# The head of a two-layer encoder trunk: first weight chunk in two halves, x transposed between the first multiplications, ScalarE's table loaded at the start

## The chip, the cores and the metric

The kernel runs on one core of a Trainium2 chip, with nothing on the other cores. The metric is the time of one execution on the device in microseconds, lower is better. A core has a matrix engine (TensorE, PE in the profile, with its weight loads as PEld), VectorE (DVE), ScalarE (ACT), GpSimd (POOL) and SyncE (SP), which here only starts transfers. Each engine works through its own instructions in order. What orders them against each other are semaphores: an instruction waits until a semaphore has reached a value. A wait holds back everything behind it on the same engine.

## The reference

Two layers over 256 tokens of width 2048. What matters here is how a layer begins: x is normed by its root mean square and a gain, and multiplied with one wide projection.

```python
def rms_norm(x, gain):
    x32 = x.astype(jnp.float32)
    y = x32 * lax.rsqrt(jnp.mean(x32 * x32, axis=-1, keepdims=True) + NORM_EPS)
    return (y * gain.astype(jnp.float32)).astype(x.dtype)
...
    for l in range(DEPTH):
        h = rms_norm(x, attn_norm[l])
        z = h @ w_in[l]
        z_cq, z_ckv, z_kr, z_q, z_k, z_v, z_a, z_g = split_cols(z, IN_SPLITS)
        a_out = mla_mixer(z_cq, z_ckv, z_kr, cos, sin, cq_norm[l], w_uq[l], ckv_norm[l], w_ukv[l],
                          q_norm[l], k_norm[l])
        a_out = rms_norm(a_out, mla_out_norm[l])
        g_out = gla_mixer(z_q, z_k, z_v, z_a, z_g, w_gate[l], b_gate[l], gla_out_norm[l])
        x = x + jnp.concatenate([a_out, g_out], axis=-1) @ w_out[l]
        h = rms_norm(x, ffn_norm[l])
        u = causal_dwconv(h @ w_up[l], conv_w[l], conv_b[l])
        gate, up = u[..., :D_FF], u[..., D_FF:]
        x = x + (jax.nn.silu(gate) * up) @ w_down[l]
```

The change touches only what happens before and during the first product of layer 0: x times the 512 columns z_cq of w_in.

## The kernel before

All products are made in two parts of a float32 number. Every weight chunk (2048 words per partition, 1 MB; called chunk 0, 1, 2, ... here) is brought by one transfer into one of three slots of `raw`. ScalarE rounds it into `hi` (`split` in its block, L514), VectorE takes the rest into `lo` (`split` in its block, L828), and TensorE makes three matmuls for each pair of tiles: hi by hi, hi by lo, lo by hi (`tokens_pass`, L1307 to L1309). `take` is TensorE's wait for a chunk's `lo`. x is treated the same way: TensorE transposes a block of x, four tiles of 128 columns for both halves of the tokens, in 8 transposes (`turn_x`, L1348), ScalarE multiplies with the gain and rounds into the first half of `hx` (`x_high`, L532, 4 instructions), VectorE makes the rest (`x_low`, L837, 4 instructions). x has four blocks, which are called x0 to x3 here; chunk q of the first product needs block xq and no other. The norm's factor is applied later, so the squares of x (`x_square`, L523, per block two activations with an accumulator) are needed only after the first product.

The first product is `first_chunk`, four times: for each of 4 tiles it waits for the tile's `hx` and makes 6 matmuls of 128x512, 24 in all; `between` says after which tile of the chunk a block of x is transposed. The orders around it are written out by hand, engine by engine:

- SyncE starts, in this order: constants, the first gain, x0, chunk 0, x1, x2, chunk 1, x3, chunk 2, fourteen small loads of parameters and positions, chunk 3, and so on. A chunk's transfer waits for the `lo` of the chunk three earlier.
- TensorE: two small transposes, x0, x1, then chunk 0 with x2 after its tile 1 and x3 after its tile 3, then chunks 1, 2, 3, then the transposes of the parameters (L1408, L1411), then the next projection (key and value, chunks 4 to 7, 1344 words each).
- ScalarE: `x_high` of x0, hi of chunk 0, `x_high` of x1, hi of chunk 1, squares of x0, `x_high` of x2, squares of x1, `x_high` of x3, hi of chunk 2, squares of x2 and of x3, hi of chunk 3, a square root (which needs all squares), hi of chunks 4 and 5.
- VectorE: `x_low` of x0, lo of chunk 0, `x_low` of x1, lo of chunk 1, `x_low` of x2 and x3, lo of chunks 2 and 3, the sum of the squares, lo of chunks 4 and 5.

Of the kernel before, what the change touches and what calls it, by code (L numbers as in the profile page):

```python
# [7 lines left out]
F32 = mybir.dt.float32  # L8
F32R = mybir.dt.float32r
I32 = mybir.dt.int32  # L10
ACT = mybir.ActivationFunctionType
ALU = mybir.AluOpType
# [15 lines left out]
C_CQ, C_CKV = 0, Q_LORA  # L28
# [17 lines left out]
K_CQ, K_KV, K_GK, K_UKV, K_GQ, K_UQ, K_GV, K_G, K_OUT, K_FFN = 0, 4, 8, 12, 14, 18, 22, 30, 38, 54  # L46
# [37 lines left out]
def trunk_program(nc, t, out):  # L84
    with ExitStack() as ctx:
        def sb(name, shape, dt=F32):
            return ctx.enter_context(nc.sbuf_tensor(name, shape, dt))

        def semaphore(name):
            return ctx.enter_context(nc.semaphore(name))  # L90
# [4 lines left out]
        raw = sb("raw", [P, SLOTS, WORDS])  # L95
        hi = sb("hi", [P, SLOTS, WORDS], F32R)
        lo = sb("lo", [P, SLOTS, WORDS], F32R)
# [19 lines left out]
        small = sb("small", [P, 208])  # L117
# [48 lines left out]
        eps = cst[:, CO_EPS:CO_EPS + 1]  # L166
# [49 lines left out]
        raw_landed = [semaphore(f"raw_landed{s}") for s in range(SLOTS)]  # L216
        a_landed = [signal(f"a_landed{q}", 16) for q in range(4)]
        hi_ready = semaphore("hi_ready")
        lo_ready = semaphore("lo_ready")
# [8 lines left out]
        const_landed = semaphore("const_landed")  # L228
# [4 lines left out]
        x_landed = [semaphore(f"x_landed{q}") for q in range(4)]  # L233
        zeroed = semaphore("zeroed")
        gain_turned = semaphore("gain_turned")
        gain_copied = semaphore("gain_copied")
        rows_turned = semaphore("rows_turned")
        rows_copied = semaphore("rows_copied")
# [95 lines left out]
        w_in = t["w_in"].rearrange("l (k p) n -> l p k n", p=P)  # L334
# [10 lines left out]
        def done(l, k):  # L345

            return l * CHUNKS + k + 1
# [29 lines left out]
        def _(sp):  # L377
            def slot(l, k):
                c = l * CHUNKS + k
                if c >= SLOTS:  # L380
                    sp.wait_ge(lo_ready, c - SLOTS + 1)
                return raw[:, k % SLOTS, :]

            def load(l, k, shape, src):
                n = shape[0] * shape[1]
                dst = slot(l, k)[:, 0:n].rearrange("p (a b) -> p a b", a=shape[0])
                sp.dma_start(dst, src).then_inc(raw_landed[k % SLOTS], 16)

            def tokens(l, k, c0, which=range(4)):
                for q in which:  # L390
                    load(l, k + q, (4, 512), w_in[l, :, 4 * q:4 * q + 4, c0:c0 + 512])

            def x_block(q):
                sp.dma_start(xk[:, :, 512 * q:512 * q + 512],
                             t["x"][0].rearrange("(b p) c -> p b c", p=P)[:, :, 512 * q:512 * q + 512]).then_inc(x_landed[q], 16)
# [38 lines left out]
            sp.dma_start(rows[0:KT, FIRST_GAIN:FIRST_GAIN + P],  # L434
                         t["attn_norm"][0].rearrange("(a b) -> a b", b=P)).then_inc(gain_landed, 16)
            x_block(0)
            tokens(0, K_CQ, C_CQ, (0,))
            x_block(1)
            x_block(2)
            tokens(0, K_CQ, C_CQ, (1,))  # L440
            x_block(3)
            tokens(0, K_CQ, C_CQ, (2,))
            parameters()
            for l in range(DEPTH):
                tokens(l, K_CQ, C_CQ, (3,) if l == 0 else range(4))
                for q in range(4):
                    dst = slot(l, K_KV + q)[:, 0:4 * KV_WIDTH].rearrange("p (a b) -> p a b", a=4)
# [55 lines left out]
        def _(act):  # L503
            def split(l, k):
                c, n = l * CHUNKS + k, words(k)
                if k >= CHUNKS:
                    l, k = l + 1, k - CHUNKS
                    n = words(k)
                if K_KV <= k < K_GK:
                    act.wait_ge(a_landed[k - K_KV].sem, a_landed[k - K_KV].at(l, 16))  # L510
                act.wait_ge(raw_landed[k % SLOTS], (c // SLOTS + 1) * 16)
                if c >= SLOTS:
                    act.wait_ge(slot_free, c - SLOTS + 1)
                act.activation(hi[:, k % SLOTS, 0:n], raw[:, k % SLOTS, 0:n], ACT.Copy).then_inc(hi_ready, 1)  # L514
# [11 lines left out]
            def x_high(l, which, q):  # L526
                banks = turn_banks(which, q)
                for n in range(2):
                    act.wait_ge(x_turned.sem, x_turned.at(l, 8 * which + 2 * q + n + 1))
                    for j in range(2):  # L530
                        tile = 4 * q + 2 * n + j
                        act.activation(hx[:, tile, 0:T], banks[:, n, j * T:(j + 1) * T], ACT.Copy,  # L532
                                       scale=gain_of_x(l, which, tile)).then_inc(h_high.sem, 1)

            def x_square(l, which, q):
                wait_x(act, l, which, q)
                for b in range(TT):
                    square_sum(xk[:, b, 512 * q:512 * q + 512], x_sq[which][:, 4 * b + q:4 * b + q + 1],
                               x_squared, x_squared.at(l, 8 * which + 2 * q + b + 1))
# [35 lines left out]
            def down(l, g, k, u):  # L575
                for q in range(4):
# [4 lines left out]
                    if g + 1 == NG and l + 1 < DEPTH and q >= 1:  # L581
                        x_square(l + 1, 0, q - 1)
                        x_high(l + 1, 0, q - 1)

            act.wait_ge(gain_copied, 1)
            x_high(0, 0, 0)
            split(0, 0)
            x_high(0, 0, 1)
            split(0, 1)
            x_square(0, 0, 0)  # L590
            for l in range(DEPTH):

                if l == 0:
                    x_high(0, 0, 2)
                    x_square(0, 0, 1)
                x_high(l, 0, 3)
                split(l, 2)
                if l == 0:
                    x_square(0, 0, 2)
                x_square(l, 0, 3)  # L600
                split(l, 3)
# [221 lines left out]
        def _(dve):  # L823
            def split(l, k):
                c, n = l * CHUNKS + k, words(k % CHUNKS)
                dve.wait_ge(hi_ready, c + 1)
                s = k % SLOTS
                dve.tensor_tensor(lo[:, s, 0:n], raw[:, s, 0:n], hi[:, s, 0:n].bitcast(F32),  # L828
                                  ALU.subtract).then_inc(lo_ready, 1)

            def x_low(l, which, q):
                banks = turn_banks(which, q)
                for n in range(2):
                    dve.wait_ge(h_high.sem, h_high.at(l, 16 * which + 4 * q + 2 * n + 2))
                    for j in range(2):
                        tile = 4 * q + 2 * n + j
                        dve.scalar_tensor_tensor(hx[:, tile, T:2 * T], banks[:, n, j * T:(j + 1) * T], gain_of_x(l, which, tile),  # L837
                                                 hx[:, tile, 0:T].bitcast(F32), ALU.mult, ALU.subtract).then_inc(h_ready.sem, 1)
# [131 lines left out]

            dve.tensor_copy(angles[:, 0, 0, :], X[:, 2, 0:ROPE // 2]).then_inc(angle_step, 1)
            dve.wait_ge(gain_copied, 1)
            x_low(0, 0, 0)
            split(0, 0)
            x_low(0, 0, 1)
            split(0, 1)
            for l in range(DEPTH):
# [310 lines left out]
        def _(pe):  # L1288
            def take(l, k):
                pe.wait_ge(lo_ready, done(l, k))  # L1290
                return hi[:, k % SLOTS, :], lo[:, k % SLOTS, :]
# [31 lines left out]

            def first_chunk(l, q, between):

                w_hi, w_lo = take(l, K_CQ + q)
                for a in range(4):
                    tile = 4 * q + a
                    pe.wait_ge(h_ready.sem, h_ready.at(l, max(4, tile + 1)))
                    for b in range(TT):  # L1330
                        mm = tokens_pass(bank2(U_CQ)[:, b, :], hx[:, tile, :], b, w_hi[:, 512 * a:512 * a + 512],
                                         w_lo[:, 512 * a:512 * a + 512], tile == 0, tile == KT - 1)
                    if a in between:
                        turn_x(l, 0, between[a])
                mm.then_inc(slot_free, 1)

            def turn_x(l, which, q):
                wait_x(pe, l, which, q)
                if which == 1 and q < 2:
                    pe.wait_ge(o_ready.sem, o_ready.at(l, 4 * q + 4))  # L1340
                elif which == 1:
                    pe.wait_ge(h_ready.sem, h_ready.at(l, 16 + 4 * (q - 2) + 4))
                banks = turn_banks(which, q)
                for n in range(2):
                    for j in range(2):
                        tile = 4 * q + 2 * n + j
                        for b in range(TT):
                            mm = pe.transpose(banks[:, n, j * T + b * P:j * T + (b + 1) * P], xk[:, b, tile * P:(tile + 1) * P], ident)  # L1348
                    mm.then_inc(x_turned.sem, 1)
# [43 lines left out]
            pe.wait_ge(gain_landed, 16)  # L1393
            pe.transpose(X[:, 3, 0:KT], rows[0:KT, FIRST_GAIN:FIRST_GAIN + P], ident[0:KT, 0:KT]).then_inc(gain_turned, 1)
            turn_x(0, 0, 0)
            turn_x(0, 0, 1)
            for l in range(DEPTH):

                if l == 0:
                    pe.wait_ge(angle_step, 1)  # L1400
                    pe.wait_ge(gain_copied, 1)
                first_chunk(l, 0, {1: 2, 3: 3} if l == 0 else {1: 3})
                for q in range(1, 4):
                    first_chunk(l, q, {})
                if l == 0:
                    pe.wait_ge(rows_landed, ROW_LOADS * 16)
# [43 lines left out]
                for j in range(2):  # L1450
                    w_hi, w_lo = take(l, K_UKV + j)
# [280 lines left out]
```

## Time and profile before

| | us |
|---|---|
| median of 3 runs | 2252.37 |
| lowest and highest of them | 2251.55, 2254.59 |
| the profiled execution's own time | 2252.84 |
| its span, first to last instruction | 2251.1 |
| TensorE busy in it, share of the span | 2171.3, 96% |
| VectorE, ScalarE busy, share | 67%, 45% |
| mean TensorE clock granted, share of full | 0.989 |

The profile is of one execution. Its times count from the first instruction. A page gives busy time for each engine and, in 40 slices, its busy tenths; a timeline gives instructions in order of time with their start, their duration, and in brackets how long the engine had been idle before and what released it. The end of a matmul is modelled and overlaps the next one, so the pace of TensorE is read from the starts.

### The profile page before, as it was taken

To read this page: it belongs to the slowest core of one execution; us is meant where nothing else is said; L and a number is where in the kernel's file an instruction comes from. 1 tells how busy PE (TensorE), PEld (TensorE's weight loads), DVE (VectorE), ACT (ScalarE), POOL (GpSimd) and SP (SyncE) were. 2 spreads that over 40 slices of the span, in tenths; PEclk is the share of its full clock that TensorE was granted. 3 is DMA by queue.
4 is the path that set the end of the run, shared out by engine and by line. 5 is a ranking of instruction groups with operands and counts; after the bars stand their busy time and mean duration, and the time that the engine had idled before them with its cause. 6 is when DMAs were issued, how large, how long until landed. Compare 5 with 4: busy or idle time off the path is not lost. (4 is left out here: it accounts for less than half of the span.)

```text
span 2251.1 us, 26696 instructions
## 1 busy us (share of the span) xinstructions
PE 2171.3 (96%) x11132; PEld 1834.0 (81%) x11132; DVE 1511.8 (67%) x1804; ACT 1006.6 (45%) x1151; POOL 15.9 (1%) x18
## 2 busy tenths in 40 slices
PE   7799889999999999999997998899999999999999
PEld 6687768888888888888885876688888888888887
DVE  5554455787777777777754554568777777787676
ACT  5555544444334344444454554354344334444442
POOL 0010000000000000000000100000000000000000
PEclk9999999999999999999998999999999999999999
DMA  7544335565555555555553444355655555555553
GB/s 214 177 137 135 131 112 187 170 204 172 189 191 192 194 187 186 189 189 190 192 173 117 156 142 140 114 188 169 206 187 176 190 191 191 189 189 184 194 190 139
DMA packets 293708, 391.90 MB, mean 174 GB/s; under 512 B 10944, under 2 KB 200180, under 8 KB 293588
## 3 DMA queue, kind: packets, MB, share of 16 engines
q1 hardware_dynamic: 293332, 390.00, 52.4%
q8 instruction: 88, 1.44, 0.3%
q0 software_dynamic: 256, 0.20, 0.1%
q14 instruction: 32, 0.26, 0.0%
HBM read 388.07 MB, written 2.10 MB: 173 GB/s over the span
## 5 line engine op out<-in xcount | busy, mean ns | idle before, releaser
L828 DVE TENSOR_TENSOR lo<-raw,hi 128x2048 fp32r<-128x2048 f32 (+2 forms) x372 | 841.2, 2262 | 416.0 <-ACT hi L514 414.6
L514 ACT ACTIVATE hi<-raw 128x2048 fp32r<-128x2048 f32 (+2 forms) x372 | 704.0, 1893 | 657.8 <-PE G L1309 351.4
L1366 PE MATMUL G<-hx,hi 128*128 128x512 f32 x1408 | 497.4, 398 | 0.0
L1366 PE MATMUL X<-hx,hi 128*128 128x512 f32 x1408 | 496.7, 397 | 0.0
L1367 PE MATMUL X<-hx,lo 128*128 128x256 f32 x1408 | 395.2, 281 | 0.0
L1367 PE MATMUL G<-hx,lo 128*128 128x256 f32 x1408 | 395.2, 281 | 0.0
L1366 PEld LDWEIGHTS X<-hx,hi 128*128 128x128 f32 x1408 | 264.3, 188 | 64.6
L1366 PEld LDWEIGHTS G<-hx,hi 128*128 128x128 f32 x1408 | 264.4, 188 | 64.3
L1367 PEld LDWEIGHTS G<-hx,lo 128*128 128x128 f32 x1408 | 266.0, 189 | 0.8
L1367 PEld LDWEIGHTS X<-hx,lo 128*128 128x128 f32 x1408 | 266.0, 189 | 0.0
L1307 PE MATMUL G<-hi,hx 128*128 128x512 f32 (+1 forms) x512 | 203.0, 397 | 15.7 <-DVE gv L1098 11.0
L1309 PE MATMUL G<-lo,hx 128*128 128x512 f32 (+1 forms) x512 | 197.3, 385 | 0.0
L1308 PE MATMUL G<-hi,hx 128*128 128x512 f32 (+1 forms) x512 | 197.1, 385 | 0.0
L1307 PE MATMUL G<-hi,mid 128*128 128x512 f32 (+1 forms) x448 | 174.6, 390 | 16.9 <-DVE gv L1098 11.2
L1309 PE MATMUL G<-lo,mid 128*128 128x512 f32 (+1 forms) x448 | 172.4, 385 | 0.0
L1308 PE MATMUL G<-hi,mid 128*128 128x512 f32 (+1 forms) x448 | 172.2, 384 | 0.0
L1307 PE MATMUL X<-hi,mid 128*128 128x512 f32 x352 | 137.1, 389 | 0.0
L1309 PE MATMUL X<-lo,mid 128*128 128x512 f32 x352 | 136.9, 389 | 0.0
L1308 PE MATMUL X<-hi,mid 128*128 128x512 f32 x352 | 136.9, 389 | 0.0
L1307 PEld LDWEIGHTS G<-hi,hx 128*128 128x128 f32 x512 | 97.9, 191 | 37.9 <-DVE gv L1098 11.9
L1307 PEld LDWEIGHTS G<-hi,mid 128*128 128x128 f32 x448 | 85.0, 190 | 36.3 <-issue 13.5
L1309 PEld LDWEIGHTS G<-lo,hx 128*128 128x128 f32 x512 | 97.5, 190 | 18.9
(250 smaller groups left out, 2230.1 us busy)
## 6 DMA issues: line engine op xcount, KB each, us to landing
raw<-in_w_up SPq DMA_DIRECT2D x176, 1024.0 KB, 5.1
raw<-in_w_down SPq DMA_DIRECT2D x88, 1024.0 KB, 5.0
raw<-in_w_in SPq DMA_DIRECT2D x56, 1024.0 KB, 5.1
raw<-in_w_out SPq DMA_DIRECT2D x32, 1024.0 KB, 5.0
raw<-in_w_uq SPq DMA_DIRECT2D x8, 768.0 KB, 4.7
raw<-in_w_in SPq DMA_DIRECT2D x8, 640.0 KB, 4.1
raw<-in_w_ukv SPq DMA_DIRECT2D x4, 1024.0 KB, 5.1
xk<-in_x SPq DMA_DIRECT2D x4, 512.0 KB, 10.9
```

Of the source, the lines that this page charges most:

```text
L514: act.activation(hi[:, k % SLOTS, 0:n], raw[:, k % SLOTS, 0:n], ACT.Copy).then_inc(hi_ready, 1)
L828: dve.tensor_tensor(lo[:, s, 0:n], raw[:, s, 0:n], hi[:, s, 0:n].bitcast(F32), ALU.subtract).then_inc(lo_ready, 1)
L1307: pe.matmul(bank, x_hi, w_hi, start=first, stop=False)
L1308: pe.matmul(bank, x_lo, w_hi, start=False, stop=False)
L1309: return pe.matmul(bank, x_hi, w_lo, start=False, stop=last)
L1366: pe.matmul(bank, w_hi[:, at:at + P], hx[:, tile, :], start=tile == 0, stop=False)
L1367: mm = pe.matmul(bank[:, T:2 * T], w_lo[:, at:at + P], hx[:, tile, 0:T], start=False, stop=tile == KT - 1)
```

## The change

The transfer of chunk 0 becomes two of half the size, each with its own semaphore (the second uses the one that the whole had), and ScalarE and VectorE round each half in an instruction of its own. TensorE begins after the first half, which holds the weights of tiles 0 and 1, and waits for the second half ahead of tile 2. The block x1 is no longer transposed ahead of chunk 0 but after its tile 1; x2 goes after tile 0 of chunk 1 and x3 after tile 2 of chunk 1. SyncE starts chunk 1 ahead of x2. ScalarE copies one element as soon as the constants are there. It rounds the first half of chunk 0 before x0; the squares of x0 go behind the rounding of x2, those of x1 behind that of chunk 2.

```diff
--- before.py
+++ after.py
@@ -233,6 +233,9 @@
         x_landed = [semaphore(f"x_landed{q}") for q in range(4)]
         zeroed = semaphore("zeroed")
         gain_turned = semaphore("gain_turned")
+        head_landed = semaphore("head_landed")
+        head_high = semaphore("head_high")
+        head_low = semaphore("head_low")
         gain_copied = semaphore("gain_copied")
         rows_turned = semaphore("rows_turned")
         rows_copied = semaphore("rows_copied")
@@ -434,10 +437,16 @@
             sp.dma_start(rows[0:KT, FIRST_GAIN:FIRST_GAIN + P],
                          t["attn_norm"][0].rearrange("(a b) -> a b", b=P)).then_inc(gain_landed, 16)
             x_block(0)
-            tokens(0, K_CQ, C_CQ, (0,))
+            for n in range(2):
+                dst = raw[:, 0, 1024 * n:1024 * n + 1024].rearrange("p (a b) -> p a b", a=2)
+                src = w_in[0, :, 2 * n:2 * n + 2, C_CQ:C_CQ + 512]
+                if n == 0:
+                    sp.dma_start(dst, src).then_inc(head_landed, 16)
+                else:
+                    sp.dma_start(dst, src).then_inc(raw_landed[0], 16)
             x_block(1)
+            tokens(0, K_CQ, C_CQ, (1,))
             x_block(2)
-            tokens(0, K_CQ, C_CQ, (1,))
             x_block(3)
             tokens(0, K_CQ, C_CQ, (2,))
             parameters()
@@ -582,20 +591,25 @@
                         x_square(l + 1, 0, q - 1)
                         x_high(l + 1, 0, q - 1)
 
+            act.wait_ge(const_landed, 16)
+            act.activation(small[:, 174:175], eps, ACT.Copy)
             act.wait_ge(gain_copied, 1)
+            act.wait_ge(head_landed, 16)
+            act.activation(hi[:, 0, 0:1024], raw[:, 0, 0:1024], ACT.Copy).then_inc(head_high, 1)
             x_high(0, 0, 0)
-            split(0, 0)
+            act.wait_ge(raw_landed[0], 16)
+            act.activation(hi[:, 0, 1024:2048], raw[:, 0, 1024:2048], ACT.Copy).then_inc(hi_ready, 1)
             x_high(0, 0, 1)
             split(0, 1)
-            x_square(0, 0, 0)
             for l in range(DEPTH):
 
                 if l == 0:
                     x_high(0, 0, 2)
-                    x_square(0, 0, 1)
+                    x_square(0, 0, 0)
                 x_high(l, 0, 3)
                 split(l, 2)
                 if l == 0:
+                    x_square(0, 0, 1)
                     x_square(0, 0, 2)
                 x_square(l, 0, 3)
                 split(l, 3)
@@ -970,8 +984,15 @@
 
             dve.tensor_copy(angles[:, 0, 0, :], X[:, 2, 0:ROPE // 2]).then_inc(angle_step, 1)
             dve.wait_ge(gain_copied, 1)
-            x_low(0, 0, 0)
-            split(0, 0)
+            for n in range(2):
+                part = slice(1024 * n, 1024 * n + 1024)
+                if n == 0:
+                    dve.wait_ge(head_high, 1)
+                    dve.tensor_tensor(lo[:, 0, part], raw[:, 0, part], hi[:, 0, part].bitcast(F32), ALU.subtract).then_inc(head_low, 1)
+                    x_low(0, 0, 0)
+                else:
+                    dve.wait_ge(hi_ready, 1)
+                    dve.tensor_tensor(lo[:, 0, part], raw[:, 0, part], hi[:, 0, part].bitcast(F32), ALU.subtract).then_inc(lo_ready, 1)
             x_low(0, 0, 1)
             split(0, 1)
             for l in range(DEPTH):
@@ -1323,9 +1344,15 @@
 
             def first_chunk(l, q, between):
 
-                w_hi, w_lo = take(l, K_CQ + q)
+                if l == 0 and q == 0:
+                    pe.wait_ge(head_low, 1)
+                    w_hi, w_lo = hi[:, 0, :], lo[:, 0, :]
+                else:
+                    w_hi, w_lo = take(l, K_CQ + q)
                 for a in range(4):
                     tile = 4 * q + a
+                    if l == 0 and tile == 2:
+                        take(l, K_CQ)
                     pe.wait_ge(h_ready.sem, h_ready.at(l, max(4, tile + 1)))
                     for b in range(TT):
                         mm = tokens_pass(bank2(U_CQ)[:, b, :], hx[:, tile, :], b, w_hi[:, 512 * a:512 * a + 512],
@@ -1393,14 +1420,14 @@
             pe.wait_ge(gain_landed, 16)
             pe.transpose(X[:, 3, 0:KT], rows[0:KT, FIRST_GAIN:FIRST_GAIN + P], ident[0:KT, 0:KT]).then_inc(gain_turned, 1)
             turn_x(0, 0, 0)
-            turn_x(0, 0, 1)
             for l in range(DEPTH):
 
                 if l == 0:
                     pe.wait_ge(angle_step, 1)
                     pe.wait_ge(gain_copied, 1)
-                first_chunk(l, 0, {1: 2, 3: 3} if l == 0 else {1: 3})
-                for q in range(1, 4):
+                first_chunk(l, 0, {1: 1} if l == 0 else {1: 3})
+                first_chunk(l, 1, {0: 2, 2: 3} if l == 0 else {})
+                for q in range(2, 4):
                     first_chunk(l, q, {})
                 if l == 0:
                     pe.wait_ge(rows_landed, ROW_LOADS * 16)
```

## Rows read from the trace of the kernel before

**Rows 1.** Page of the profile, its head.
```profile
span 2251.1 us, 26696 instructions
```
**Rows 2.** TensorE's waits, 17 to 130 us: releaser, us in total, times, longest us.
```profile
PE G L1307 <- DVE gv L1098: 11.1, 2, 5.6
```
**Rows 3.** Timeline of SyncE: start us, us, engine, line, what is transferred (x0, chunk 0).
```profile
1.65 0.42 SPq L394 DMA_DIRECT2D xk<-in_x  x1
2.12 0.47 SPq L387 DMA_DIRECT2D raw<-in_w_in  x1
```
**Rows 4.** Transfers issued at 1.3 to 2.2 us: size, us from issue to landing.
```profile
xk<-in_x SPq DMA_DIRECT2D x1, 512.0 KB, 7.0
raw<-in_w_in SPq DMA_DIRECT2D x1, 1024.0 KB, 9.7
```
**Rows 5.** Timeline of ScalarE and VectorE up to TensorE's first large matmul.
```profile
3.56 0.29 DVE L966 TENSOR_SCALAR rs<-cst 128x128 f32<-128x128 f32 x1 [2.44 <-DMA cst<-in_consts]
9.95 1.28 ACT L532 ACT_TABLE_LOAD   x1 [9.95 <-PE G L1348]
11.24 1.57 ACT L532 ACTIVATE hx<-G,first_gain 128x256 fp32r<-128x256 f32 x4
12.19 1.66 DVE L837 SCALAR_TENSOR_TENSOR hx<-G,first_gain,hx 128x256 fp32r<-128x256 f32 x4 [7.22 <-ACT hx L532]
12.69 1.93 ACT L514 ACTIVATE hi<-raw 128x2048 fp32r<-128x2048 f32 x1
14.64 2.29 DVE L828 TENSOR_TENSOR lo<-raw,hi 128x2048 fp32r<-128x2048 f32 x1 [0.79 <-ACT hi L514]
17.25 1.91 ACT L514 ACTIVATE hi<-raw 128x2048 fp32r<-128x2048 f32 x1 [1.18 <-DMA raw<-in_w_in]
```
**Rows 6.** Timeline of TensorE: chunk 0 and the transposes of x2 inside it.
```profile
17.19 0.76 PE L1307 MATMUL G<-hi,hx 128*128 128x512 f32 x1 [2.00 <-DVE lo L828]
21.17 0.58 PE L1307 MATMUL G<-hi,hx 128*128 128x512 f32 x1
22.06 1.03 PE L1348 MATMUL X<-cst,xk 128*128 128x128 f32 x8
22.85 0.49 PE L1307 MATMUL G<-hi,hx 128*128 128x512 f32 x1
```
**Rows 7.** Timeline, from the transposes of x3 to chunk 2 and the end of chunk 3.
```profile
25.72 1.03 PE L1348 MATMUL X<-cst,xk 128*128 128x128 f32 x8
26.35 1.57 ACT L532 ACTIVATE hx<-X,first_gain 128x256 fp32r<-128x256 f32 x4 [0.72 <-PE X L1348]
27.80 1.94 ACT L514 ACTIVATE hi<-raw 128x2048 fp32r<-128x2048 f32 x1
29.60 0.64 ACT L523 ACTIVATE rs<-xk 128x512 f32<-128x512 f32 x1
32.11 0.50 PE L1307 MATMUL G<-hi,hx 128*128 128x512 f32 x1
32.57 1.90 ACT L514 ACTIVATE hi<-raw 128x2048 fp32r<-128x2048 f32 x1
39.99 1.54 DVE L828 TENSOR_TENSOR lo<-raw,hi 128x1344 fp32r<-128x1344 f32 x1
43.24 0.26 PE L1408 MATMUL X<-cst,gv 50*128 50x50 f32 x1
```
**Rows 8.** Stretches: us, busy time PE, PEld, DVE, ACT, POOL, PEclk, DMA.
```profile
268.30:270.70 2.40, 0.00 (x0) 0.00 (x0) 2.40 (x4) 0.87 (x2) 0.00 (x0) 1.00 0.14 55
270.70:274.00 3.30, 3.26 (x16) 2.52 (x16) 0.05 (x1) 0.00 (x0) 0.00 (x0) 0.50 0.89 287
97.20:99.90 2.70, 2.70 (x7) 2.12 (x8) 0.00 (x0) 0.00 (x0) 0.00 (x0) 0.50 0.86 274
1422.50:1424.80 2.30, 0.03 (x2) 0.02 (x1) 2.21 (x7) 1.91 (x1) 0.00 (x0) 1.00 0.93 292
1424.80:1428.00 3.20, 3.20 (x18) 2.10 (x19) 3.17 (x6) 0.00 (x0) 0.00 (x0) 1.00 0.32 121
```

## The prediction, made before the changed kernel ran

> **What bounds the kernel now.** I read the page first. TensorE is busy 96% of the span, so whatever moves the end must move TensorE's work or a wait of it [rows 1]. TensorE's waits come next. Its first large matmul starts at 17.19 us [rows 6]; from there to 130 us the only waits of weight are two for the copy gv, 5.6 us the longest [rows 2]. From 17.19 to the parameters' transposes at 43.24 TensorE works nearly without a gap: four chunks, x2 and x3 [rows 6, 7]. So the head costs 17.19 us plus the work of the first four chunks, and each microsecond by which the start of the key-value projection moves goes to the end, unless a later wait takes it up.
>
> Why does it start at 17.19? x0 lands at 1.65 + 7.0 = 8.65 and chunk 0 at 2.12 + 9.7 = 11.8 [rows 3, 4]. ScalarE loads its table from 9.95 to 11.23, rounds x0 to 12.69, then chunk 0; VectorE's lo of it runs from 14.64 to 16.93 [rows 5]. The last link is that lo, as TensorE's release says [rows 6].
>
> **The new start.** The first half of chunk 0 is behind x0 in the queue. From x0's landing to the whole chunk's are 3.15 us, so half comes at about 8.65 + 1.6 = 10.2. Bounds: 8.7 (right behind x0) and 11.8 (no sooner than the whole did). I take 10.2, since the bytes ahead of it are the same as ahead of the whole.
>
> ScalarE's table load moves to the landing of the constants, 3.5, and ends by about 5, ahead of x0: its 1.28 us leave the path [rows 5]. The one-element copy behind it hides too. One transfer more on SyncE costs 0.47 at issue [rows 3]; chunk 1 and x1 to x3 are issued long before they are used. Chunk 1 now stands ahead of x2; even behind it, it was there at 17.25 [rows 5], and is needed at 21.3 below.
>
> A half costs ScalarE about 1.93/2 + 0.1 = 1.05 and VectorE 2.29/2 + 0.1 = 1.2; the 0.1 is the overlap of two that follow each other. `x_low` of x0 is 4 instructions in 1.66 [rows 5]. So: hi of the first half 10.25 to 11.3, `x_high` of x0 to 12.75, hi of the second half to 13.75 on ScalarE; lo of the first half 11.3 to 12.5, `x_low` of x0 to 14.15, lo of the second half to 15.3 on VectorE. TensorE needs the first two of VectorE's; 0.26 us lie between 16.93 and 17.19, and I take 0.2. It starts at **14.36**, 2.83 us earlier. The second half is used only at its tile 2, past 20 us, and is hidden by 5 us.
>
> **What the new order then costs.** The pace: 12 matmuls and all of a cold start took 22.06 - 17.19 = 4.87; 8 transposes 0.79; 12 matmuls at full clock 22.85 to 25.72, 2.87 [rows 6, 7]; a whole chunk (43.24 - 32.11)/2 = 5.57 [rows 7].
>
> There is a chain from the transposes of a block to the first matmul of the next chunk: transposes of x3 at 25.72, `x_high` 26.35, hi of chunk 2 at 27.80, its lo behind that, chunk 2 at 32.11. That is **6.39 us** [rows 7]. ScalarE does `x_high` first and the rounding of the chunk after it, in both kernels. Before, 24 matmuls of chunk 1 ran over this chain and covered all but 0.1 of it. The change takes that cover away.
>
> - Tile 0 and 1 of chunk 0: 14.36 + 4.87 = 19.23. The transposes of x1, now here, start then and not at 13.2. TensorE: + 0.79 + 2.87 = 22.89 at the end of chunk 0. ScalarE is done with chunk 0 at 13.75 but stands at `x_high` of x1 until 19.8, with the rounding of chunk 1 queued behind it. lo of chunk 1 is there at 19.23 + 6.39 = 25.62. TensorE waits **2.73 us**.
> - Chunk 1: 6 matmuls 1.44, x2 0.79, 12 matmuls 2.87, and the transposes of x3 start at 25.62 + 5.1 = 30.72. Only 6 matmuls are left behind them: TensorE ends chunk 1 at 30.72 + 0.79 + 1.44 = 32.95, and chunk 2 is there at 30.72 + 6.39 = 37.11. Wait: **4.16 us**. The squares of x0, before `x_high` of x3, end at 30.6 and hide.
> - The squares of x1 come between the rounding of chunk 2 and of chunk 3. Two blocks of squares took 32.57 - 29.60 = 2.97 [rows 7], so this one adds 1.49; hi of chunk 3 follows that of chunk 2 by 4.77 + 1.49 = 6.26, against 5.57 of matmuls: a wait of 0.7 if chunk 2 runs at full clock.
>
> At full clock throughout: 37.11 + 6.26 = 43.37 for chunk 3, 48.94 for its end, against 43.24. That is **+5.7 us**, although TensorE starts 2.83 earlier. The same by parts: - 2.83 + 0.79 (x1 inside) + 2.73 + 4.16 - 0.1 + 0.7 = + 5.45; the rest is in the slower first matmuls after each break.
>
> Behind chunk 3 nothing new is late. lo of chunk 5 ended at 39.99 + 1.54 = 41.5, 8.9 after the hi of chunk 3 began at 32.57 [rows 7]. The new hi of chunk 3 begins at 39.1 (43.37 less 32.11 - 27.80), so lo of chunk 5 ends at 48.0 and that of chunk 4 1.5 earlier; TensorE asks for chunk 4 after 48.94. The transfers of chunks 5 and 6 wait for lo of chunks 2 and 3, so are issued 5 us later too, and have 6 to 8 us until they are read.
>
> **The clock.** During a wait of 2.4 us at 268.3 to 270.7 the granted clock was 1.00, and for the 3.3 us after it 0.50, the 1.2 GHz level; after the wait of 5.6 us that ended at 97.16 it was 0.50 for 2.7 us. After a wait of 2.27 us within 1422.5 to 1424.8 it stayed at 1.00, the 2.4 GHz level [rows 8, 2]. So the wait of 4.16 lies between two after which it was low, and that of 2.73 is nearest to the one of 2.4. The stretch at half rate costs half its length: 3.3/2 = 1.65 after the first, and 3.0/2 = 1.5 (between the two rows) after the second. With the latter, chunk 2 takes 7.1, and the 0.7 in front of chunk 3 is gone. Sum: 37.11 + 1.65 = 38.76; + 5.57 + 1.5 = 45.83; + 5.57 = 51.4; that is 51.4 - 43.24 = **+8.2 us**. Bounds of the clock's part: 0 and 1.65 for the first, 0 and 1.9 for the second.
>
> The start of chunk 0 shows the low level by its starts, 9 in 3.98 us from 17.19 to 21.17, 0.44 each, against 0.23 later, though its column says 1.00; the rise came 4 us after TensorE began [rows 6]. I keep 4.87 for the first 12 matmuls. The Trainium skill (TensorE: Matmul & The Clock Gate, Part 4: PE-mode transpose) says that transposes do not count as busy for the clock in the way matmuls do. That speaks against this change: it puts 8 transposes close behind the point at which the clock rises.
>
> **Rivals.**
> - A, the forecast: both waits, and low clock after both. The profiled time 2252.84 stands 0.5 over the median 2252.37; against the median, 2252.4 + 8.2 = 2260.6. Chance 0.38.
> - B: both waits, low clock only after the second: 37.11 + 5.57 + 1.5 + 5.57 = 49.75, +6.5, 2258.9. For it: 2.27 us without a fall. Chance 0.23.
> - C: both waits, no fall of the clock: +5.7, 2258.1. Against it: 4.16 is far over 2.4. Chance 0.07.
> - D: the first half lands no sooner than the whole chunk, at 11.8: start at 15.96. All behind it is anchored on TensorE's start, so + 1.6 on A: 2262.2. Chance 0.09. (The Trainium skill, DMA: Bandwidth & Descriptors, its table of two cost components, gives each transfer a fixed cost of about 2.0 us; if the halves paid it one after the other, the first would be near this bound.)
> - G: the clock is still low when x1's transposes begin. At half the rate they take 0.8 more, 2261.4. Before, the rise at about 21.3 left 0.7 us to the transposes at 22.06 [rows 6]. Chance 0.06.
> - E: a later wait takes the delay up. The two for gv have 5.6 and 5.5 us; if they were anchored on something that doesn't move (a transfer, a free running engine), 8 us would vanish there and the time be 2252.4. Against it: what stands in front of gv on VectorE is the lo of a chunk, which waits for ScalarE, which waits for TensorE to free a slot. Chance 0.09.
> - F, the other side: the chain doesn't bind and the start's gain stays, 2252.4 - 2.8 + 0.8 - 0.8 = 2249.6 (x1's transposes only change place). It decides at the chain's length: under the 3.66 us of TensorE's work behind x1 and under 2.2 behind x3. Measured is 6.39. It would need ScalarE to round chunks 1 and 2 before `x_high`, which its order forbids, or the chunks' `lo` to be asked for later. Chance 0.08.
>
> **How the numbers follow.** Predicted 2260.6, the likeliest case. The range: C less 1.5 (half landing at 8.7, measurement) at the bottom, 2256.6; at the top A with D's 1.6 and 0.3 of the rest, 2262.5. It leaves out E and F, 0.17. Within 0.2% is 4.5 us, about what a measurement of this kernel can tell from no change. Slower by more: A to D and G less a rest for a start or clock better than in C, 0.80. F's 2.8 us are 0.12%, so F counts mostly as the same: with E and that rest 0.17. Faster keeps 0.03 of F.
>
> **What would show it.** Right: table load at 3.6; TensorE's first large matmul at 14 to 15; a wait of TensorE for lo L828 of about 2.7 before chunk 1 and about 4.2 before chunk 2; granted clock 0.50 in a stretch from 37; the first parameters' transpose at 49 to 52. Wrong: no wait before chunk 2 (the chain is shorter than I read it), a first matmul past 15.5 (half landed late), or a parameters' transpose at 50 with an end that is not later (a later wait took it up).

## The result, and the profile after

The changed kernel takes 2260.25 us (median of 9 runs, 2258.24 to 2261.89), the kernel before 2252.37 (median of 9, 2249.71 to 2254.91). The ratio is 1.0033, with a 95% interval of 1.0025 to 1.0042: slower by 0.33%, 7.9 us on the medians. The forecast was 2260.6.

The profiled execution took 2258.24, with a span of 2256.5, the lowest of the nine. So it shows 5.4 us of the 7.9, and where the rest is has a part of its own below.

TensorE's waits between 10 and 130 us, in the changed kernel (releaser, us in total, times, longest):

```profile
PE G L1328 <- DVE gv L1119: 11.1, 2, 5.6
PE G L1328 <- DVE lo L842: 6.6, 2, 4.0
PE G L1328 <- DVE hx L851: 3.9, 1, 3.9
```

The first answers to [rows 2] and is the same. The second is new: TensorE waits twice, 6.6 us together, for the lo of a weight chunk. The third is the wait for x0, ahead of the first large matmul.

The timeline of ScalarE, for the head, answers to [rows 5] and the ScalarE lines of [rows 7]:

```profile
0.74 1.28 ACT L595 ACT_TABLE_LOAD   x1 [0.74 <-PEq L1749]
10.13 1.06 ACT L598 ACTIVATE hi<-raw 128x1024 fp32r<-128x1024 f32 x1 [6.43 <-DMA raw<-in_w_in]
11.10 1.55 ACT L541 ACTIVATE hx<-G,first_gain 128x256 fp32r<-128x256 f32 x4
12.52 1.07 ACT L601 ACTIVATE hi<-raw 128x1024 fp32r<-128x1024 f32 x1
20.44 1.57 ACT L541 ACTIVATE hx<-G,first_gain 128x256 fp32r<-128x256 f32 x4 [6.85 <-PE G L1375]
21.88 1.93 ACT L523 ACTIVATE hi<-raw 128x2048 fp32r<-128x2048 f32 x1
...
33.56 1.57 ACT L541 ACTIVATE hx<-X,first_gain 128x256 fp32r<-128x256 f32 x4 [1.11 <-PE X L1375]
35.00 1.93 ACT L523 ACTIVATE hi<-raw 128x2048 fp32r<-128x2048 f32 x1
...
41.34 1.90 ACT L523 ACTIVATE hi<-raw 128x2048 fp32r<-128x2048 f32 x1
```

Read the brackets. At 20.44 ScalarE had been idle for 6.85 us, and what ended it was a transpose of TensorE. The rounding of chunk 1, at 21.88, needed nothing from TensorE; its data had landed at 15.8 (issued at 4.48, landed 11.3 us later). It stood in the queue behind x1. The same holds at 33.56 and 35.00 for chunk 2, which had landed at 22.4.

The timeline of TensorE answers to [rows 6] and [rows 7]:

```profile
14.24 0.76 PE L1328 MATMUL G<-hi,hx 128*128 128x512 f32 x1 [3.85 <-DVE hx L851]
19.50 1.34 PE L1375 MATMUL G<-cst,xk 128*128 128x128 f32 x8
20.59 0.48 PE L1328 MATMUL G<-hi,hx 128*128 128x512 f32 x1
26.19 0.50 PE L1328 MATMUL G<-hi,hx 128*128 128x512 f32 x1 [2.60 <-DVE lo L842]
28.30 1.91 PE L1375 MATMUL X<-cst,xk 128*128 128x128 f32 x8
32.93 1.04 PE L1375 MATMUL X<-cst,xk 128*128 128x128 f32 x8
39.31 0.50 PE L1328 MATMUL G<-hi,hx 128*128 128x512 f32 x1 [3.96 <-DVE lo L842]
52.02 0.26 PE L1435 MATMUL X<-cst,gv 50*128 50x50 f32 x1
```

TensorE begins 2.95 us earlier (14.24 against 17.19) and reaches the parameters' transposes 8.78 us later (52.02 against 43.24). The transposes of x2 at 28.30 took 1.6 us up to the next matmul where 0.79 had been enough [rows 6]. The granted clock says why; the same table of stretches as [rows 8] (the last three columns are clock, DMA share, GB/s):

```profile
22.00:24.00 2.00, 1.59 (x8) 0.97 (x6) 1.13 (x4) 1.81 (x2) 0.00 (x0) 1.00 1.09 292
26.00:28.00 2.00, 1.81 (x6) 1.46 (x7) 0.14 (x1) 0.00 (x0) 0.00 (x0) 0.73 0.38 69
28.00:30.00 2.00, 2.00 (x11) 1.80 (x9) 0.00 (x0) 0.60 (x2) 0.00 (x0) 0.50 0.99 303
32.00:34.00 2.00, 2.00 (x14) 1.77 (x13) 0.00 (x1) 0.89 (x4) 0.00 (x0) 1.00 0.00 0
40.00:42.00 2.00, 2.00 (x8) 1.58 (x7) 0.00 (x0) 1.97 (x5) 0.00 (x0) 0.65 0.74 184
42.00:44.00 2.00, 2.00 (x7) 1.52 (x6) 0.73 (x1) 1.98 (x2) 0.00 (x0) 0.50 0.60 169
44.00:46.00 2.00, 2.00 (x10) 1.68 (x9) 1.63 (x2) 0.87 (x3) 0.00 (x0) 1.00 0.00 0
```

Up to the first wait the clock is 1.00, the 2.4 GHz level (22 to 24 us). Behind each of the two waits it drops to 0.50, 1.2 GHz, and is back at 1.00 by 32 and by 44 us. The second execution of the changed kernel, below, had only the second of these two falls.

### The profile page after: what moved, and what is told of

It is laid out like the page before. It is cut to its first block and busy times, and to the rows that moved or that the text cites. A ratio compares the mean times of both kernels' runs of the same rounds, so it can differ in the third digit from the quotient of the medians.

```text
span 2256.5 us, 26701 instructions
## 1 busy us (share of the span) xinstructions
PE 2171.4 (96%) x11132; PEld 1834.4 (81%) x11132; DVE 1512.4 (67%) x1805; ACT 1006.9 (45%) x1153; POOL 15.9 (1%) x18
```

## The experiments

Theory: between the transposes of a block of x and the next chunk there are 6.4 us of work on ScalarE and VectorE, since both round the block first and the chunk behind it; the change leaves too little of TensorE's work to run over them. The main rivals: the transfers in their new order or in halves are late; the transposes inside TensorE's stream cost the time; the clock alone does. A good mark is the first transpose of the parameters, 43.24 us before and 52.02 after: it ends the stretch that the change touches.

**Rounding the chunk first.** ScalarE's edit; VectorE's is the same with `x_low`:

```diff
-            x_high(0, 0, 1)
             split(0, 1)
+            x_high(0, 0, 1)
+            split(0, 2)
...
                 x_high(l, 0, 3)
-                split(l, 2)
+                if l > 0:
+                    split(l, 2)
```

> The changed kernel, but on ScalarE and VectorE chunk 1 is rounded ahead of block x1 and chunk 2 ahead of x2 and x3 (before: behind x1 and x3). TensorE's order, the halves, the squares stay. The chain theory (TensorE waits 2.6 and 4.0 us because the rounding of the next chunk is queued behind a block that TensorE transposes late): both waits go, chunk 1 starts near 23.5 us (it was 26.19) and chunk 2 near 30.8 (39.31). But hi of chunk 3 still stands behind the squares of x1, x2 and x3, so a new wait of about 3 us appears before chunk 3, and the first transpose of the parameters comes at 45 to 46.6 us (changed kernel 52.02, before 43.24); time about 2 to 3 us over before. The rival (the transfers in their new order, or the transposes inside TensorE's stream, cost the time): the waits before chunks 1 and 2 stay above 2 us and the transpose of the parameters stays near 52.

Both waits are gone and the forecast third one is there. TensorE's timeline:

```profile
14.54 0.77 PE L1332 MATMUL G<-hi,hx 128*128 128x512 f32 x1 [3.56 <-DVE hx L853]
19.80 1.43 PE L1379 MATMUL G<-cst,xk 128*128 128x128 f32 x8
39.74 0.50 PE L1332 MATMUL G<-hi,hx 128*128 128x512 f32 x1 [3.04 <-DVE lo L844]
47.03 0.26 PE L1439 MATMUL X<-cst,gv 50*128 50x50 f32 x1
```

The mark is at 47.03. Transfers, halves and TensorE's order were left as in the changed kernel, so none of them makes the two waits by itself. The 3.04 us of wait before chunk 3 are the squares: six of them stand on ScalarE ahead of hi of chunk 3. The mark is 0.4 past my bracket; behind this wait the granted clock was 0.50 from 41.1 to 44.4 us, for which I had allowed nothing. The whole took 2259.09 (10 runs; ratio 1.0024, 1.0015 to 1.0033), 6.5 us over before, where I had said 2 to 3. So the waits came as expected and the end did not (see below).

**And the squares behind chunk 3.** On ScalarE, over the edit above:

```diff
+                split(l, 3)
                 if l == 0:
                     x_square(0, 0, 1)
                     x_square(0, 0, 2)
-                x_square(l, 0, 3)
-                split(l, 3)
+                    x_square(0, 0, 3)
```

(Layer 1 keeps its order.)

> As the kernel that rounds first, and on ScalarE the squares of x1, x2 and x3 go behind hi of chunk 3. Chain theory with the squares' term (1.49 us each block): no wait over 1 us before chunks 1, 2 and 3; TensorE starts at 14.2, x1 inside at 19.5, and the first transpose of the parameters comes at 41.5 to 42.5 us, 0.7 to 1.7 ahead of before's 43.24; time 2250 to 2252, the same as before or 0.1% less. If something else than the order on ScalarE eats the earlier start, it stays over 44 us.

No wait is left in the head, and the mark comes at 42.15, 1.1 us ahead of before:

```profile
15.05 0.76 PE L1333 MATMUL G<-hi,hx 128*128 128x512 f32 x1 [3.53 <-DVE hx L854]
20.30 1.04 PE L1380 MATMUL G<-cst,xk 128*128 128x128 f32 x8
42.15 0.26 PE L1440 MATMUL X<-cst,gv 50*128 50x50 f32 x1
```

2250.48 us in 11 runs; ratio 0.9989, 0.9980 to 0.9997. So with the same halves, the same early table and the same places of the transposes the kernel is faster than before. What lost the time is the order on ScalarE and VectorE, once the transposes come late: the kernel before has the same order and no such wait. In this execution x0's transposes begin at 9.55, against 8.42 in the changed one, so part of the early start is missing.

**x3 one tile earlier.** `{0: 2, 2: 3}` becomes `{0: 2, 1: 3}` in the changed kernel.

> The changed kernel with x3 transposed after tile 1 of chunk 1 instead of after tile 2: 6 matmuls more (1.4 us) run behind the transposes. Chain theory: the wait before chunk 2 is 6.39 less what runs over it, so it falls from 4.0 by up to 1.4 to 2.6, or to about 3.2 if the squares of x0 hold ScalarE 0.5 us longer; chunk 2 starts 0.9 to 1.4 earlier than 39.31. A rival in which chunk 2 waits for its transfer or for a slot: the wait grows and chunk 2 starts at the same 39.3.

```profile
25.66 0.50 PE L1328 MATMUL G<-hi,hx 128*128 128x512 f32 x1 [2.57 <-DVE lo L842]
36.37 0.50 PE L1328 MATMUL G<-hi,hx 128*128 128x512 f32 x1 [3.14 <-DVE lo L842]
42.68 0.50 PE L1328 MATMUL G<-hi,hx 128*128 128x512 f32 x1 [0.58 <-DVE lo L842]
48.35 0.26 PE L1435 MATMUL X<-cst,gv 50*128 50x50 f32 x1
```

The wait is 3.14: 1.4 us more cover, less the half microsecond in which the squares of x0 still hold ScalarE, as worked out. The third wait, 0.58, shows here because chunk 2 ran at full clock. Chunk 2 starts 2.9 us earlier than 39.31 and not 0.9 to 1.4, since the clock fell after neither wait. Even so the one execution took 2260.19, as long as the changed kernel takes.

**The order alone.** Chunk 0 whole, no early table; the rest as in the changed kernel:

```diff
-            for n in range(2):
-                dst = raw[:, 0, 1024 * n:1024 * n + 1024].rearrange("p (a b) -> p a b", a=2)
-                src = w_in[0, :, 2 * n:2 * n + 2, C_CQ:C_CQ + 512]
...
+            tokens(0, K_CQ, C_CQ, (0,))
```

> Only the new order (transposes of x1, x2, x3, squares, chunk 1's transfer ahead of x2); chunk 0 comes whole and ScalarE's table is loaded at its first use, as before. My theory: TensorE's first large matmul at 17.2 as before, both waits as in the changed kernel (2.6 and 4.0), parameters' transpose at 52.0 + 2.9 = 54.9 us, time 2261 to 2265, about 11 us over before. The rival that the halves themselves do harm: less than 8 us over before.

2263.54 (4 runs, ratio 1.0040, 1.0024 to 1.0055), 11.0 over before. First matmul at 17.32, waits of 2.59 and 3.97:

```profile
17.32 0.76 PE L1310 MATMUL G<-hi,hx 128*128 128x512 f32 x1 [6.48 <-DVE lo L831]
27.99 0.50 PE L1310 MATMUL G<-hi,hx 128*128 128x512 f32 x1 [2.59 <-DVE lo L831]
39.52 0.50 PE L1310 MATMUL G<-hi,hx 128*128 128x512 f32 x1 [3.97 <-DVE lo L831]
52.27 0.26 PE L1411 MATMUL X<-cst,gv 50*128 50x50 f32 x1
```

The mark is at 52.27 and not at 54.9, where I had put it: in this execution the clock did not fall after the first wait, and the first 12 matmuls took 4.28 instead of 5.26, because the clock rose earlier behind their start. The length of the waits is the theory's, the clock's part changes from one execution to the next.

**The halves and the table alone**, in the order of before (x1 transposed ahead of chunk 0, `{1: 2, 3: 3}`, squares and transfers as they were):

> The kernel before with the two halves of chunk 0 and the early table alone; x1 is transposed ahead of chunk 0, x2 and x3 inside it, squares and transfers as before. TensorE stands at the transposes of x1 until that block has landed (13 to 14 us), so its first large matmul comes at 15.2 to 15.8 instead of 14.2. Chain theory: 24 matmuls run over the chain behind x3, so no wait over 0.5 us before chunks 1 to 3, and the parameters' transpose comes at 41.2 to 42 us; time 2250 to 2251.5. The rival that the halves do harm: the transpose of the parameters at or behind 43.2.

2250.44 (11 runs; ratio 0.9989, 0.9980 to 0.9997). x1's transposes start at 13.46, TensorE's first large matmul at 15.08, x2's transposes at 19.04, with no wait behind, and the mark is at 40.40, 0.8 ahead of my bracket. So this part of the change does what it says. It is worth 2.1 us at TensorE's start (15.08 against 17.19) and 2.8 at the mark; the rest is the clock, which rose earlier here, so that the first 12 matmuls took 3.96 instead of 4.87:

```profile
13.46 1.97 PE L1375 MATMUL G<-cst,xk 128*128 128x128 f32 x8 [2.74 <-DMA xk<-in_x]
19.04 1.03 PE L1375 MATMUL X<-cst,xk 128*128 128x128 f32 x8
40.40 0.26 PE L1435 MATMUL X<-cst,gv 50*128 50x50 f32 x1
```

**The table loaded late.** The changed kernel without its one-element copy.

> The changed kernel without the one-element copy. If the table's load waits for ScalarE's first real work (as before, at 9.95), it costs 1.28 us ahead of the rounding of the first half: TensorE's first large matmul 1.3 us after where it stands in the changed kernel, so some 7.1 us behind the first transpose of x0 in place of 5.8. Rival: ScalarE idles up to the landing of the half, so the load hides by itself and the first large matmul stays at 5.6 to 5.8 us behind that transpose.

```profile
10.56 1.28 ACT L596 ACT_TABLE_LOAD   x1 [10.56 <-DMA raw<-in_w_in]
11.86 1.06 ACT L596 ACTIVATE hi<-raw 128x1024 fp32r<-128x1024 f32 x1
53.83 0.26 PE L1433 MATMUL X<-cst,gv 50*128 50x50 f32 x1
```

The load waits for the half. TensorE's first large matmul is at 15.96, 6.95 us behind x0's first transpose at 9.01, against 14.24 - 8.42 = 5.82 in the changed kernel: 1.1 us, close to the 1.28. My first branch holds: the copy is worth its place at the start and at the mark, which comes at 53.83. At the end it can't be seen: the one execution took 2260.15.

**Matmuls in the waits.** Behind chunk 0 ten and behind chunk 1 fifteen matmuls whose results nobody uses, into banks that are free there:

```diff
+                if l == 0 and q < 2:
+                    where = (X[:, 3, :], G[:, 3, :])[q]
+                    for i in range((10, 15)[q]):
+                        pe.matmul(where, hx[:, 0, 0:P], hx[:, 0, :], start=True, stop=True)
```

> The changed kernel with 10 extra matmuls of 128x512 behind chunk 0 and 15 behind chunk 1 (results unused), which lie in TensorE's two waits. They change no wait's end. If the low clock behind the waits is what costs the 3 us that go beyond the waits (9.0 us for chunk 1 with x2 and x3 against 7.15 at full clock, 12.7 for chunks 2 and 3 against 11.1), then the granted clock stays 1.00 from 20 us on, chunk 2 starts 1.6 us earlier, a wait of about 0.6 comes before chunk 3 and the parameters' transpose comes at 49 to 50 us; time 2256.5 to 2259. Rival (the clock falls anyway, or the slow matmuls have another cause): transpose at 52 or later.

In the head it went as expected. The waits shrink to what the extra matmuls leave of them, the clock stays at 1.00, and the mark comes at 49.18:

```profile
25.68 0.50 PE L1328 MATMUL G<-hi,hx 128*128 128x512 f32 x1 [0.32 <-DVE lo L842]
37.20 0.50 PE L1328 MATMUL G<-hi,hx 128*128 128x512 f32 x1 [0.55 <-DVE lo L842]
43.51 0.50 PE L1328 MATMUL G<-hi,hx 128*128 128x512 f32 x1 [0.57 <-DVE lo L842]
49.18 0.26 PE L1439 MATMUL X<-cst,gv 50*128 50x50 f32 x1
```

But the kernel took 2260.85 (5 runs; ratio 1.0031, 1.0018 to 1.0043), no less than the changed one. That was a miss, so both ran again on one chip.

> The changed kernel itself, once more, beside the one with the extra matmuls on the same chip. Time 7 to 9 us over before, the parameters' transpose anywhere from 48.9 (no fall of the clock after the two waits) to 52.2 us (a fall after each).

> The changed kernel with the extra matmuls in its two waits, once more, for more runs. If what the clock gives back in the head reaches the end, it is 1.5 to 3 us faster than the changed kernel of this same call. If the later falls of the clock, at the waits from 90 to 340 and from 1200 to 1460 us, take it back, the two agree within 1 us and the transpose of the parameters at 49.2 us alone shows the gain.

The changed kernel: 2261.04 (9 runs, 2255.55 to 2262.87; ratio 1.0030, 1.0019 to 1.0042), mark 49.29 in the profiled execution, with waits of 2.62 and 3.95 us but only one fall of the clock this time, the second. With the extra matmuls: 2261.49 (7 runs, 2258.0 to 2262.55; 1.0036, 1.0024 to 1.0049), mark 48.76. The second branch of the last expectation holds: they agree within 1 us. What the clock costs or spares in the head is not seen at the end. The test is weaker than it was meant to be: with a mark of 49.29 the changed kernel had little left to gain in that execution, and how often the clock falls in the executions without a profile isn't known.

**x0 ahead of the first half.** Over the kernel with the squares last, ScalarE and VectorE round x0 first and the first half of chunk 0 behind it.

> As the kernel with the squares last, and x0 is rounded ahead of the first half of chunk 0 on ScalarE and VectorE. ScalarE has nothing to do between the transposes of x0 and the half's landing, so the block's 1.45 us start earlier. TensorE's first large matmul comes 5.0 to 5.3 us behind the first transpose of x0 in place of 5.5 to 5.8, the parameters' transpose 0.3 to 0.5 earlier relative to it; time 2249.5 to 2251. Rival: the half's rounding, now behind, is the later one and nothing is gained.

2250.43 (11 runs; ratio 0.9988, 0.9978 to 0.9997), mark at 40.23. x0's transposes begin at 7.41 in this execution and the first large matmul at 12.72, 5.31 behind them, against 15.05 - 9.55 = 5.50 with the squares last. The distance shrank by 0.2, less than the 0.3 to 0.5 I had said. With the squares last, ScalarE had waited for the half and began it at 10.94; here it begins the half at 10.15, right behind x0, so now ScalarE is the limit. From x0's first transpose to the mark it is 32.8 us here and 32.6 there. The edit is worth nothing that these runs can tell; the early mark is x0's early landing.

## Where the end differs from the mark

At the mark the profiled changed kernel was 8.8 us behind, at the end 5.4. TensorE's later waits show where it came back. The kernel before:

```profile
308.58 2.39 PE L1638 MATMUL X<-half,z 128*64 128x256 f32 x5 [2.27 <-DVE sq L1231]
329.65 3.67 PE L1682 MATMUL X<-cst,v 128*128 128x128 f32 x16 [5.61 <-DVE v L1247]
```

The changed one:

```profile
317.45 1.29 PE L1665 MATMUL X<-half,z 128*64 128x256 f32 x5 [2.27 <-DVE sq L1252]
337.03 3.67 PE L1709 MATMUL X<-cst,v 128*128 128x128 f32 x16 [5.61 <-DVE v L1268]
```

At 308.58 the distance is 8.87 (317.45 - 308.58); at the next wait it is 7.38. The wait of 2.27 in front is the same; but the same first five matmuls took 2.39 us before and 1.29 after, near half the rate. The clock fell there in the one execution and not in the other. Five or six waits of 2.27 to 5.62 us in each layer give such a chance, and one taken or spared moved the distance by 1.5 us here. Smaller steps of this kind follow, and from 1425 us on the distance is 5.4.

Span less mark, of the profiled executions: before 2207.9; changed 2204.5 and 2204.5; order alone 2204.7; late table 2204.5; chunk first 2210.4; x3 earlier 2210.1; halves alone 2210.4; squares last 2207.7; x0 first 2207.0; extra matmuls 2211.7 and 2209.5. The work behind the mark is the same in all, and it took 2204.5 to 2211.7. Of the five whose clock fell in the head, four (changed twice, order alone, late table) have 2204.5 to 2204.7 and one (chunk first) 2210.4; the seven without a fall there have 2207.0 to 2211.7. So an execution that pays a fall in the head looks as if it were spared one later. That is weak, though: three of these four (changed twice, order alone) were the fastest of the runs they were taken with, and the late table ran once.

The granted clock goes with most of the spread. Summed from the mark to 2240 us, the stretches at 0.50 last 44.4 us in the four at 2204.5 to 2204.7; 47.8 in before, squares last, x0 first and chunk first (2207.0 to 2210.4); 51.2 in halves alone, x3 earlier and the second with extra matmuls (2209.5 to 2210.4); and 54.6 in the first with extra matmuls (2211.7). It does not explain all of it, since 47.8 stands beside 2207.0 and beside 2210.4. Why the falls come where they do was not tested and stays open. Nor is it settled why the kernels with extra matmuls end 8 to 9 us late with a mark only 5.5 to 5.9 late.

## Why the prediction was right

- The half: it landed 7.9 us after its issue at 2.12, at 10.0; forecast 10.2. The second landed 9.1 us after its issue at 2.63, at 11.7, where the whole chunk had been at 11.8. So rival D fell. The Trainium skill (DMA: Bandwidth & Descriptors, the two cost components) gives a fixed cost of about 2.0 us a transfer, in its section on transfers that GpSimd issues; SyncE issues these. The second half landed 1.7 us behind the first and no later than the whole had, so the two did not pay such a cost one after the other.
- The start: 14.24 against 14.36. The sequence of ScalarE and VectorE came as worked out, 1.06 and 1.55 us a piece against 1.05 and 1.45 to 1.6. The first 12 matmuls behind it took 5.26 against 4.87; over the profiled executions they took 3.96 to 5.26.
- The table: it loaded at 0.74, not at 3.5; it did not wait for the constants. Nothing hung on it.
- The chain: 39.31 - 32.93 = 6.38 against 6.39. The waits: 2.60 and 3.96 against 2.73 and 4.16. The third, 0.7, was hidden by the low clock as said, and was 0.58 and 0.57 where the clock stayed up.
- The clock: it fell after both waits. Chunk 1 with two blocks took 9.0 us (26.19 to 35.19) against the 7.4 it took without a fall in the second execution (25.04 to 32.43), 1.6 where 1.65 stood; chunks 2 and 3 took 12.71 against 11.13, 1.6 where 1.5 stood. The mark: 52.02 against 51.4. That both falls came was not certain: the second execution of the changed kernel and the one with the order alone had the second fall only, as in rival B, which puts the mark at 49.75; it was at 49.29 in the former. And the reading behind it was incomplete: against a fall after 2.73 us the prediction sets a wait of 2.27 us at 1424.8 that had none, but the wait of 2.27 us at 308.58 in the same trace did have one.
- Rival G, the transposes at the point of the rise: it half happened. In the profiled execution the clock rose among them, and they took 1.09 (19.50 to 20.59) instead of 0.79; 1.18 in the chunk-first kernel, and 0.79 in the second execution of the changed one. Its full 0.8 was not seen. The prediction's further point, that transposes do not count for the clock as matmuls do, has a row against it. In the halves-alone kernel a wait of 5.62 us was followed by 16 transposes and nothing else, and the granted clock rose from 0.50 to 1.00 before the first matmul behind them (two lines of the timeline, two stretches):

```profile
328.74 3.29 PE L1709 MATMUL X<-cst,v 128*128 128x128 f32 x16 [5.62 <-DVE v L1268]
331.79 0.48 PE L1328 MATMUL G<-hi,a_split 128*128 128x512 f32 x1
329.00:331.40 2.40, 2.40 (x13) 2.40 (x13) 0.64 (x2) 1.49 (x4) 0.00 (x0) 0.50 0.97 372
331.52:331.78 0.26, 0.26 (x5) 0.26 (x4) 0.26 (x2) 0.26 (x2) 0.00 (x0) 1.00 0.00 0
```

- The step that was too simple is "each microsecond goes to the end". For the waits it about held: with other orders on ScalarE and VectorE they went, and 9.8 us with them (2250.48 against 2260.25), of which the waits themselves are 7.1 (2.60, 3.96 and the 0.58 before chunk 3). For the clock's part it was not shown: extra matmuls that kept the clock up brought the mark from 52.0 to 49.2 and the time not at all. With no fall in the head the prediction gives +5.7 (rival C); these kernels were 5.9 and 5.5 late at the mark and ended 8.0 and 8.9 over before. So the 2.5 us that I added for the clock in the head (8.2 less 5.7) stand for something that no run has isolated, and in that part it is luck that the number came out so close.
- Rival E, that the waits for gv take the delay up: no; they are 5.61 and 5.52 in every kernel.

The version with the squares last (2250.48), the one with x0 first as well (2250.43) and the halves alone (2250.44) beat the kernel before by 0.11 to 0.12% and the changed one by 0.43%; the three can't be told apart.

## What to carry to other kernels

When work is moved on one engine, look at what stands behind its result in the queues of the others. Here an operation that needed nothing from the moved step waited for it all the same, because it was next in line; count the work that used to run over that chain, and the new wait is the difference. If a step must come later, let the engines behind it first do whatever is ready. And with an effect of a few microseconds, compare the stretch that was changed by a mark at its end; the end of a single execution may say 5.4 where the medians say 7.9.

## What the runs showed of the hardware

How long TensorE had waited did not alone decide whether its clock fell. Over the twelve profiled executions a fall to 0.50 came with the wait of 2.46 us in each layer all 24 times, with the wait of 2.27 us that follows it 4 times of 24, with the wait of 2.57 to 2.62 us in the head 2 times of 5, not with the one of 3.14 us (x3 earlier) but with the one of 3.04 us (chunk first), and 4 times of 4 with those of 3.95 to 3.97 us. So with waits of 2.27 to 3.14 us a fall is possible and not certain, and the place counts, since the same wait gives the same answer in nearly every execution. What in the place counts was not tested.

The load of ScalarE's table ran at 0.74 us where the first activation waited only for the constants, ahead of their landing, and at 10.56 where it stood behind the wait for the half. So the place of the first activation in the program moved it by nearly 10 us.
